# A decoder layer's mixer: the first block of each of two products by seven multiplications instead of eight, with the stored and reloaded operands that this needs

**Profile.** How to read it: one execution, slowest core, us unless ns; L and a number is a source line. 1 busy time by engine, 2 the same in 40 slices (tenths; PEclk the granted TensorE clock), 3 DMA queues, 4 the chain that set the end, 5 groups by cost and what they waited for, 6 DMA issues and landing times.

```text
span 1593.1 us, 30063 instructions
## 1 busy us (share of the span) xinstructions
PE 1583.8 (99%) x12361; PEld 1535.1 (96%) x12361; DVE 999.7 (63%) x1371; ACT 561.7 (35%) x868; POOL 707.8 (44%) x521
## 2 busy tenths in 40 slices
PE   9999999999999999999999999999999999999998
PEld 6889999999999999999978899999999999999998
DVE  7757856686683337768875574544444456685865
ACT  4223332222223335334333632222222234453544
POOL 1011444545544444535640325444444444565675
PEclk9999999999999999999999999999999999999999
DMA  6202011422413333465333402533343356673723
GB/s 220 76 1 80 28 54 34 127 76 65 126 60 129 107 107 108 153 206 181 120 114 120 146 28 74 160 107 107 107 107 107 107 147 173 214 239 107 240 106 134
DMA packets 155842, 187.27 MB, mean 118 GB/s; under 512 B 7403, under 2 KB 138083, under 8 KB 155451
## 3 DMA queue, kind: packets, MB, share of 16 engines
q1 hardware_dynamic: 152635, 182.41, 36.2%
q10 hardware_dynamic: 3072, 2.95, 0.6%
HBM read 133.74 MB, written 48.72 MB: 115 GB/s over the span
## 4 chain that ended last, share of the span: by engine, by line
PE 97%; DMA 1%; POOL 0%; SPq 0%; ACT 0%; issue 0%; DVE 0%; POOLq 0%; ACTq 0%; DVEq 0%
PE ps L439 92%; PE ps L474 2%; PE ps L551 1%; DMA tp_f<-ht_dram 1%; PE ps L534 0%; PE ps L449 0%; PE ps L733 0%; PE ps L717 0%; SPq L1032 0%; ACT tp L1709 0%; DVE tp L2508 0%; PE ps L528 0%; POOL x_late L1240 0%; DVE g L2610 0%; POOLq L178 0%
## 5 line engine op out<-in xcount | busy, mean ns | idle before, releaser
L439 PE MATMUL ps<-tp,ring_hi 128*128 128x258 f32 x7226 | 1173.5, 283 | 1.0 <-DVE g L2613 0.7
L439 PEld LDWEIGHTS ps<-tp,ring_hi 128*128 128x128 f32 x7226 | 1001.8, 190 | 2.1 <-issue 1.9
L439 PE MATMUL ps<-tp,ring_lo 128*128 128x258 f32 x3624 | 740.4, 283 | 0.0
L439 PEld LDWEIGHTS ps<-tp,ring_lo 128*128 128x128 f32 x3624 | 567.8, 190 | 0.0
L1168 POOL TENSOR_TENSOR ring_lo<-ring_f,ring_hi 128x512 fp32r<-128x512 f32 (+1 forms) x240 | 344.4, 1456 | 343.5 <-DVE ring_f L1986 209.2
L1168 POOL TENSOR_TENSOR ring_lo<-stage,ring_hi 128x512 fp32r<-128x512 f32 (+1 forms) x196 | 289.9, 1488 | 408.8 <-ACT ring_hi L1313 408.5
L1313 ACT ACTIVATE ring_hi<-ring_f 128x512 fp32r<-128x512 f32 (+1 forms) x240 | 149.9, 625 | 505.0 <-DVE ring_f L1981 166.8
L1313 ACT ACTIVATE ring_hi<-stage 128x512 fp32r<-128x512 f32 (+1 forms) x196 | 120.3, 618 | 229.6 <-PE ps L439 160.1
L1978 DVE TENSOR_TENSOR ring_f<-stage 128x512 f32<-128x512 f32 (+1 forms) x60 | 59.4, 990 | 99.0 <-DMA stage<-in_w_in 52.4
L439 PE MATMUL ps<-tp 128*128 128x512 f32 (+1 forms) x384 | 72.0, 340 | 0.0
L439 PEld LDWEIGHTS ps<-tp 128*128 128x128 f32 x384 | 59.0, 189 | 8.1
(11 more groups left out here) (271 smaller groups left out, 1447.6 us busy)
## 6 DMA issues: line engine op xcount, KB each, us to landing
stage<-in_w_in SPq DMA_DIRECT2D x24, 1024.0 KB, 5.9
ht_dram<-ht SPq DMA_DIRECT2D x44, 258.0 KB, 4.5
hid_dram<-hq SPq DMA_DIRECT2D x40, 258.0 KB, 3.0
stage<-in_w_gate SPq DMA_DIRECT2D x10, 1024.0 KB, 7.1
stage<-in_w_up SPq DMA_DIRECT2D x10, 1024.0 KB, 5.4
tp_f<-ht_dram SPq DMA_DIRECT2D x16, 516.0 KB, 6.4
stage<-in_w_down SPq DMA_DIRECT2D x8, 1024.0 KB, 5.3
tp_f<-hid_dram SPq DMA_DIRECT2D x12, 516.0 KB, 8.4
```

The lines of the kernel that those rows point to most:

```text
L439: ins = pe.matmul(o, w, xc, start=first and n == 0, stop=last and n == 2, skip_group_check=onto)
```

**Timings so far.**

- median of 3 runs: 1595.23 us (1594.76 to 1595.33)
- the profiled execution's own time: 1594.81 us
- its span in the trace: 1593.1 us
- TensorE clock granted: 0.999 of full
- PE busy: 1583.8 us, 99%
- DVE, ACT, POOL busy: 63%, 35%, 44%
- chain that ended last, share of PE: 97%

**Computes.**

```python
    y_a = jnp.einsum("btc,cd->btd", u * chunk_spatial_mix(v, w_s, b_s), w_a_out)
...
    y_b = jnp.einsum("btc,cd->btd", b_gate * short_conv(xp, conv_w), w_b_out)
    h = jax.nn.sigmoid(r_a) * y_a + jax.nn.sigmoid(r_b) * y_b
```

**Modification.** Blocks 24 and 28 become blocks of seven multiplications, and join the others in the pipelined order, in which the first multiplication of a block is issued ahead of the last one of the block before. Their totals are therefore needed earlier. For a, DVE forms the four totals in a slot that is idle then, two at the end of block 17 and two at the end of block 18; they are stored to a new DRAM buffer and loaded into their slots in block 23, each as soon as that block's multiplication that reads the slot is done; splits into hi and lo follow in block 23 and block 24. For b, the quarters and the totals, which lay in DRAM before already, are loaded by the same rule in the last block of a (27), and the slots are permuted. b's lo for its operands 3, 1 and 2 is formed by DVE in block 27, for 4, 5 and 6 in block 28.

```diff
 PBANK = [Y, W, Y, Z, X, Z, X]
 PLAIN_BANK = [Z, W, Y, X]
 SLOT_A = [6, 0, 1, 7, 2, 3, 4, 5]
-SLOT_M = [2, 0, 1, 6, 3, 4, 7, 5]
+SLOT_M = [0, 3, 1, 7, 2, 6, 4, 5]
 SLOTS_M = [SLOT_M[s] for s in (0, 4, 2, 5, 6, 3, 7)]
-H_SLOT = [0, 2, 3, 1]
+H_SLOT = [3, 0, 2, 1]
+B_ORDER = [0, 3, 1, 2, 4, 5, 6]
 SLOTS_A = [SLOT_A[s] for s in (0, 4, 2, 5, 6, 3, 7)]
...
 K_FIRST = [0, J - 2 * MP, J - MP, J]
 
-FIRST_HALF_EVEN = (0, 2, 1, 3)
-QORDER = {0: (1, 0, 3, 2), 1: (0, 1, 2, 3), B_A: FIRST_HALF_EVEN}
-QORDER.update({b: (1, 3, 0, 2) for b in (B_B, B_F, B_UP0)})
+QORDER = {0: (1, 0, 3, 2), 1: (0, 1, 2, 3)}
+QORDER.update({b: (1, 3, 0, 2) for b in (B_F, B_UP0)})
 
...
-            for i in range(4):
-                bank_free(B_A - 1, PLAIN_BANK[i])
-                half(B_A, i, PLAIN_BANK[i], lambda q: (a_lo, (2, 1, 3, 4)[q]))
-            for r in range(B_A + 1, B_B):
+            for r in range(B_A, B_B):
                 for p in range(7):
-                    if r == B_A + 1 and p in (1, 3, 4, 6):
-                        pe.wait_ge(tx_lo, (1, 3, 4, 6).index(p) + 5)
+                    if r == B_A:
+                        pe.wait_ge(a_lo, p + 1)
                     product(r, p)
-            for i in range(4):
-                bank_free(B_B - 1, PLAIN_BANK[i])
-                half(B_B, i, PLAIN_BANK[i], lambda q: (b_lo, (3, 1, 4, 2)[q]))
-            for r in range(B_B + 1, B_F):
+            for r in range(B_B, B_F):
                 for p in range(7):
-                    if r == B_B + 1 and p in (1, 3, 4, 6):
-                        pe.wait_ge(b_lo, (1, 3, 4, 6).index(p) + 5)
+                    if r == B_B:
+                        pe.wait_ge(b_lo, B_ORDER.index(p) + 1)
                     product(r, p)
...
+            def b_load(p):
+                if p in D_ROWS:
+                    n, src, count = D_ROWS[p], ob_dram, t_in
+                    sp.wait_ge(q_saved[n], 16 * MP)
+                else:
+                    n, src, count = D_TOTAL[p], bt_dram, total_in
+                    sp.wait_ge(ht_saved[n], 16 * MP)
+                sp.dma_start(slot_f(SLOTS_M[p], 1), src[n]).then_inc(count[n], 16)
...
+            def at_save(t):
+                sp.wait_ge(tx_sum, 5 + t)
+                sp.dma_start(at_dram[t], slot_f(SLOT_A[1], t % 2)).then_inc(at_saved, 16)
+
+            def at_load(p):
+                t = D_TOTAL[p]
+                sp.wait_ge(at_saved, 64)
+                sp.wait_ge(prod_done, done(B_A - 1, p))
+                sp.dma_start(slot_f(SLOTS_A[p], 1), at_dram[t]).then_inc(total_in[t], 16)
...
             for b in range(B_RA, B_A):
+                last = b == B_A - 1
                 spill = (ra_dram, rb_dram)[(b - B_RA) // MP]
+                if last:
+                    at_load(1)
                 for i, n in enumerate(SPILL):
-                    if b == B_A - 1 and i == 3:
-                        gate_load(B_A, (0,))
+                    if last and i == 1:
+                        at_load(3)
+                        at_load(4)
+                    if last and i == 3:
+                        at_load(6)
+                        gate_load(B_A, SPILL[0:3])
                     sp.wait_ge(gate_ready, 4 * (b - B_RA) + i + 1)
                     sp.dma_start(spill[b % MP, :, n], q[:, n]).then_inc(q_saved[n], 16)
-                    if b == B_A - 1 and i == 0:
+                    if last and i == 0:
                         load(b + 2)
-                if b == B_A - 1:
-                    gate_load(B_A, (2, 1, 3))
+                if last:
+                    gate_load(B_A, SPILL[3:4])
                 else:
                     load(b + 2)
+                if b in (B_RA + 1, B_RA + 2):
+                    for t in (0, 1) if b == B_RA + 1 else (2, 3):
+                        at_save(t)
 
...
             for b in range(B_A, B_F):
                 if b == B_A + 1:
-                    sp.wait_ge(prod_done, BASE[B_A + 1])
-                    ob_load(1)
+                    sp.wait_ge(at_saved, 64)
+                    b_load(0)
                 if b + 2 < B_F:
                     load(b + 2)
                 if b == B_B - 1:
-                    for i, n in enumerate((3, 0, 2)):
+                    for p, i in ((3, 0), (1, 1), (2, 2)):
                         sp.wait_ge(prod_done, done(b, i))
-                        ob_load(n)
-                if b + 1 < B_F:
+                        b_load(p)
+                    gate_load_one(b + 1, 0, SPILL[0])
+                    for p, i in ((4, 1), (5, 2), (6, 3)):
+                        sp.wait_ge(prod_done, done(b, p))
+                        b_load(p)
+                        gate_load_one(b + 1, i, SPILL[i])
+                elif b + 1 < B_F:
                     gate_load(b + 1)
...
         def total_rows(n, gg):
-            return tp_f[SLOT_A[4 + n]][:, 1, gg, :, 0:256].rearrange("p k (h d) -> p k h d", h=2)
+            return tp_f[SLOT_A[1]][:, n % 2, gg, :, 0:256].rearrange("p k (h d) -> p k h d", h=2)
...
                 if last:
                     a_split(0)
-                    at_split(0)
+                    prepare(r + 1, 0, 1)
                 else:
                     prepare(r + 1, 0, 2)
                 act.wait_ge(ht_ready, 4 * MP)
                 act.wait_ge(q_saved[0], 16 * (MP + r - B_RA))
                 c11_act(r, q[:, 0], ACT.Sigmoid).then_inc(gate_ready, 1)
                 if last:
+                    prepare(r + 1, 1, 2)
+                    a_split(1)
+                    prepare(r + 1, 2, 3)
                     a_split(2)
-                    prepare(r + 1, 0, 2)
-                    at_split(1)
-                    prepare(r + 1, 2, 3)
+                    prepare(r + 1, 3, 5)
...
                     a_split(3)
-                else:
-                    s1(r + 1)
-                    prepare(r + 1, 6)
+                s1(r + 1)
+                if last:
+                    prepare(r + 1, 5, 6)
+                    a_split(4)
+                prepare(r + 1, 6)
                 gate(2, c21_done, r)
 
-            def b_split(n):
-                act.wait_ge(t_in[n], 16)
-                act.activation(slot(SLOT_M[n], 0), slot_f(SLOT_M[n], 1), ACT.Copy).then_inc(b_hi, 1)
-
-            def bt_split(t):
-                act.wait_ge(total_in[t], 16)
-                act.activation(slot(SLOT_M[4 + t], 0), slot_f(SLOT_M[4 + t], 1), ACT.Copy).then_inc(b_hi, 1)
-
-            at_split(3)
-            prepare(B_A + 1, 0, 3)
-            at_split(2)
-            prepare(B_A + 1, 3)
+            def b_split(p):
+                act.wait_ge(*((t_in[D_ROWS[p]], 16) if p in D_ROWS else (total_in[D_TOTAL[p]], 32)))
+                act.activation(slot(SLOTS_M[p], 0), slot_f(SLOTS_M[p], 1), ACT.Copy).then_inc(b_hi, 1)
+
+            a_split(5)
+            prepare(B_A + 1, 0, 1)
+            a_split(6)
+            prepare(B_A + 1, 1, 6)
+            s1(B_A + 1)
+            prepare(B_A + 1, 6)
             for r in range(B_A + 1, B_B):
-                s1(r)
                 if r < B_B - 1:
                     prepare(r + 1, 0, 5)
                     if r == B_A + 1:
-                        b_split(1)
+                        b_split(0)
+                    s1(r + 1)
                     prepare(r + 1, 5)
                 else:
+                    prepare(r + 1, 0, 2)
                     b_split(3)
-                    prepare(r + 1, 0, 1)
-                    b_split(0)
-                    prepare(r + 1, 1, 2)
+                    prepare(r + 1, 2, 3)
+                    b_split(1)
+                    prepare(r + 1, 3, 5)
                     b_split(2)
-                    prepare(r + 1, 2)
+                    s1(r + 1)
+                    prepare(r + 1, 5, 6)
+                    b_split(4)
+                    prepare(r + 1, 6)
...
             for n, r in enumerate(range(B_RA, B_A)):
                 last = r == B_A - 1
                 if not n:
                     b_totals(MP - 1)
                 sums(r + 1, 0)
-                if last:
-                    at_total(0)
                 for i in range(4):
                     dve.wait_ge(q_saved[i], 16 * (MP + n))
                 if last:
-                    a_rest(1)
+                    a_rest(0)
                 u2(r)
                 u4(r, q[:, 1])
                 sums(r + 1, 1)
                 c22(r, q[:, 3], q[:, 1])
                 if last:
-                    a_rest(2)
+                    a_rest(1)
                 sums(r + 1, 2)
                 c12(r, q[:, 1])
+                if last:
+                    a_rest(2)
                 sums(r + 1, 3)
+                c21(r, q[:, 2])
                 if last:
+                    a_rest(3)
+                elif n == 1:
+                    for t in range(4):
+                        dve.wait_ge(ht_saved[t], 16 * MP)
+                    at_total(0)
                     at_total(1)
-                c21(r, q[:, 2])
-                if r == B_A - 2:
-                    a_rest(0)
...
```

(201 more changed lines are left out.)

13 lines of the change are left out of this document (removed).

**After the run.** New time over old: 1.0075, so slower.

| | before | after |
|---|---|---|
| median of 4 runs | 1595.1 us (1594.76 to 1595.33) | 1607.13 us (1606.12 to 1607.7) |
| ratio | | 1.0075, 95% interval 1.0059 to 1.0091 |
| span of the profiled execution | 1593.1 us | 1605.9 us |
| granted clock, mean | 0.999 | 0.995 |
| matmuls | 12361 | 12313 |

What follows compares the result with a forecast made beforehand. The prediction took TensorE to bound the kernel: 5.7 us saved, less 2.3, 0.5 and 0.3 us of waits, gave 2.6 us saved and 1592.6 us, range 1590.4 to 1595.3.

Steps and rivals of the forecast that it cites:

- Two multiplications less save 5.7 us: One multiplication fewer in each of two blocks takes 2 x 2.86 = 5.7 us off TensorE, the critical engine.
- The start of a just fits, 0.3 us: At the start of a, VectorE's rests and sums just fit; 0.3 us of loss is allowed there.
- Operand 2 is late in b, 2.3 us, and 0.5 us for operands 1 and 5: TensorE waits about 2.3 us for operand 2, formed behind c21, and 0.5 us more for operands 1 and 5 together.
- VectorE's chain in block 27 takes about 10 us where 7.9 are left: Behind c22, two rests, two sums, two gates, c12 and c21 take about 10 us; 7.9 us are left.
- One and the same rest took 2.88 us and 2.30: VectorE's same rest took 2.88 us beside 2.30, cited in the case that VectorE runs late in block 24 as well.
- The stores and loads overlap: The extra stores and loads of the totals overlap with everything else; no time was charged for them.
- The way named to the other side: VectorE late in block 24 too, doubling block 28's waits: 6 us or more lost, 1595.5 us or a little above; slower 0.06.

**Why the prediction was wrong.**

The forecast was 2.6 us saved, 1592.6 us; measured were 12.0 us lost, 1607.13 us, outside its range and on the other side. The main cause of the slowdown: at the start of a and of b VectorE forms the operands' rests in the same in-order queue as the combination of the products, and it came 3.3 to 4.9 us too late three times, because GpSimd's instructions beside it stretched it and because it started late. TensorE waited 12.7 us for it, and its clock, at the lower of its two levels for a while behind the three long waits, cost 5.1 us more. Over what was forecast, 7.3 us were lost at the start of a and 7.5 at that of b. With VectorE's rests cut to a quarter the kernel took 1589.05 us; with only GpSimd's weight rests in the four blocks around the two starts cut to a quarter, and VectorE's work whole, 1592.89 us.

- **Two multiplications less save 5.7 us.** Right. The forecast took 0.119 us for a matmul, from 168 or 169 in 20 us, a count that has those that straddle the ends of the stretch in it; 48 of the measured 0.1205 us are 5.8 us, and with VectorE's rests cut to a quarter the kernel was 5.7 us below the one before.
- **The start of a just fits, 0.3 us.** This step failed most: the forecast had the operands' rests and the weight sums fit. TensorE waited 1.03 and 4.85 us there and lost 1.7 us by the clock, 7.6 us in all. Two things were missed. The weight sums of the first block of a are new in block 23, where a plain block needed none; the first of them stands ahead of everything else and waited 6.98 us for the weight load. And no duration had the work of GpSimd beside it in view: in this stretch one weight sum took 1.79 us, not 0.68, and a quarter's rest 4.52 + 1.23 us, where 2.62 + 0.17 were measured with less work on GpSimd. Issuing the weight load earlier brought 2.7 us alone (1604.48 us).
- **Operand 2 is late in b, 2.3 us, and 0.5 us for operands 1 and 5.** The mechanism was right (VectorE late behind the last multiplications), places and sizes were wrong: 2.8 us were forecast, 6.9 us of waits and 3.4 us by the clock measured. The first wait was for operand 1, 3.32 us, as VectorE had waited 2.57 us for operand 3's split, which stood ahead of it though it was wanted later; operand 2's rest ended at 728.0 us, just as TensorE, at the lower clock, reached it. The second was for `u2`, 3.56 us, behind operand 5's rest of 3.40 us.
- **VectorE's chain in block 27 takes about 10 us where 7.9 are left.** This size came out, though by the low ends of rests of 2.3 to 2.9 us and sums of 0.7 to 1.1: from operand 3's rest to the end of `c21`, at 725.3 us, it took 10.4 us. (`c22` waits for the fifth multiplication, not the fourth; its time of 707.0 us is right.) What failed is the start, 2.57 us late, and the stretch behind it: in block 28 two rests took 3.28 and 3.40 us and a weight sum 1.78, and that chain up to `u2` had only 0.5 us in the forecast.
- **One and the same rest took 2.88 us and 2.30.** The forecast saw this and gave no reason. VectorE's instructions with both inputs in SBUF are stretched while GpSimd subtracts beside them: a gate's multiplication took 964 and 1532 ns on the mean with both inputs there and 688 ns with one in PSUM. With GpSimd's weight rests cut to a quarter the same chain of VectorE was 7.0 us shorter in a (22.4 for 29.4 us) and 6.1 us in b (18.7 for 24.8). The Trainium skill states the rule, "SBUF — State Buffer", section "Who interferes with whom": VectorE's second SBUF input comes through a read interface that GpSimd also uses, so an instruction with two SBUF inputs and a GpSimd instruction that reads SBUF block each other. The trace agrees on both sides, as GpSimd's own instructions went from 1.3 us to between 2.1 and 2.6 on the mean of three.
- **Nothing said of the clock.** The prediction counted a wait as its own length. In the changed kernel, behind waits of 4.85, 3.32 and 3.56 us the granted clock fell to 1.2 GHz for a while and cost 1.7 us each time, 5.1 us in all.
- **The stores and loads overlap.** Right for the most part, and not wholly. With the loads of operands cut to a quarter the kernel still took 1604.05 us, 3.1 us less than the changed kernel, and TensorE's waits shrank by 0.7 us only. But VectorE's wait of 2.57 us for operand 3's split, which itself waited for its load, fell to 1.15 us. The stores weren't tried alone.
- **The way named to the other side**, VectorE late in a too and the waits in b doubled, is what happened, at 1607.13 us and not the 1595.5 "or a little above" that went with it. It allowed for a loss of 6 us or more by VectorE, where the waits alone were 12.7 us, and had no clock in it.

**What to carry to other kernels.**

Before work of the critical engine is cut, lay out the in-order queue of the engine that feeds it over the stretch that gets shorter, with every new instruction at the place where it stands and the wait at its head; an instruction that was a no-op before (here the weight sums) may bring a wait for a load to the front. For VectorE take durations from rows where GpSimd works beside it, if both inputs lie in SBUF, and shorten or move GpSimd's work as readily as VectorE's. And price a long wait of TensorE above its length: in these traces TensorE ran at the lower clock for a while behind each of 2.97 us or more.

**What the runs showed of the hardware.**

- Two-input VectorE instructions with both inputs in SBUF took up to 1.2 us more each beside GpSimd's subtractions (1.79 for 0.68 us; 3.40 for 2.30 us; 1.86 at the most for 0.69), and those with one input in PSUM nothing (0.68 to 0.70 us throughout). The addition was never more than the 1.3 us of one of GpSimd's instructions alone, and did not grow with VectorE's own length. With GpSimd's instructions at a quarter of their size the weight sums and gates that had taken 1.78 and 1.79 us between operand 3's rest and `u2` in b took 0.94 to 0.96.
- GpSimd's subtraction, 1.3 us alone, took up to 3.4 us beside them.
- The clock fell towards the end of, or shortly behind, every wait of TensorE of 2.97 us or more in the middle of the products (2.97, 3.32, 3.50, 3.56, 3.63, 4.11 and 4.85 us), and with none of up to 2.55 us. What it cost didn't follow the wait's length: 1.7 us after 4.85, and also after 3.32 and 3.56; with the weight load earlier 3.1 us after 3.63 and 2.9 after 2.97; with the operands' loads cut 1.5 us after 4.11 and 2.6 after 3.50.
